# Router of a two-layer diffusion backbone: rows read ahead of their norm, weights folded into the router's columns

## The chip, the cores and the metric

One core of one Trainium2 chip runs the whole model once. The metric is the device time of one execution in microseconds. The engines named below are TensorE (PE), VectorE (DVE), ScalarE (ACT), GpSimd (POOL) and SyncE (SP), which only issues weight loads here.

## What is computed

Two layers over 512 latent and 256 context tokens, 1024 features, fp32. Each layer has a mixer (windowed attention, a short convolution and differential attention side by side), an output projection with a gated residual, and then an expert-choice mixture of experts (MoE), whose router is what the change touches. Cut to that part:

```python
def _rmsnorm(x, g):
    y = x * rsqrt(mean(x * x, axis=-1) + EPS)
    return y * g
...
hx2 = _rmsnorm(x, norm2[l]) * (1.0 + sc2) + sh2        # sc2, sh2 from the conditioning, one row per stream
x = x + g2 * _ec_moe(hx2, router[l], w_gate[l], w_up[l], w_down[l])
...
def _ec_moe(h, router, ...):                           # router: 1024 x 16 experts
    aff = softmax(h @ router)
    g, idx = top_k(aff over tokens, cap)               # 64 latent, 32 context tokens per expert
    ...
```

Layer 0 does this for latents and context (two streams with their own sc2, sh2), layer 1 for latents alone.

## The kernel before

Tokens are in blocks of 128: four latent blocks and two context blocks (NX = 4, nq = 6 in layer 0, 4 in layer 1). Every engine runs its own list of instructions in a fixed order written by hand, and semaphores tie the lists together. A wait holds back all that stands behind it on its engine.

The attention of a layer runs in steps, first the differential ones (kind D), then the windowed ones (kind W). A step passes through PE (scores), DVE (maximum), ACT (exponent), DVE (reciprocal and scaling), PE (transposes L1328), ACT (copies), PE (product with the values, L1357) and DVE (`mixed`, the copy L1903), each engine working on steps one to four apart. After the last D step's copy, POOL squares all the differential outputs (L809), which `sqd` takes.

The router stage follows. Block by block, PE does the output projection (`mixed_rows`, L1407: 16 matmuls of 128x512, which the trace shows as 32 records), DVE multiplies by the gate and adds the residual (L2066, L2067, then semaphore `x1`), ACT squares and takes the root (L1075, L1076, `ort`), DVE the reciprocal (L2073), ACT scales the row (L1079, `oxn`), PE transposes the normed row (`turned_rows`, L1423, `ot`), DVE and ACT apply scale and shift to four column tiles each (L2087, L1086, `od` and `oa`), PE multiplies by the router in four strips (`logit_parts`, L1435, `lp`), ACT copies the parts (L1092, `lc`) and PE adds them to the logits (`logits`, L1444, `lg`). PE does the router's part for block t in the middle of the projection of block t + 1. The normed row also goes to memory, from where the experts' tokens are gathered.

When the four latent blocks have logits, DVE forms the softmax (`shifted`, `affinities`), PE transposes it (`turn_lists`), and DVE picks the tokens eight at a time (`lists_in`, `best_eight` rounds 0 to 7), writes them out (`slots_out`), PE spreads them (`slots_across`) and DVE merges them (`latents_merged`, from L2036). In layer 0 this is woven into blocks 4 and 5, and in layer 1 all of it comes after the last block. Then POOL gathers the first expert's rows and the MoE starts. Its weights, 192 loads of 1 MB per layer, are issued by SP into slots that PE frees.

In layer 0 DVE also multiplies out the conditioning of layer 1 between these steps (`ahead_sums`, L1772).

## Time and profile before

| | |
|---|---|
| median of 3 runs | 1896.89 us (1892.24 to 1897.79) |
| the profiled execution, its own time | 1896.28 us |
| its span, first to last instruction | 1894.1 us |
| granted TensorE clock, mean | 0.973 |
| busy: PE, DVE, ACT, POOL | 1757.3, 784.9, 370.6, 230.5 us |
| layer 0: attention, output projection and router | 180 to 392, 395 to 506 us |
| MoE of layer 0, layer 1 | about 506 to 1015, 1414 to 1884 us |

Times in the trace count from the first instruction. The busy columns are sums over an engine. They do not say which engine a stretch waits for, which the chain of waits and the order of starts do.

### The profile page before, as it was taken

The page shows a single profiled execution, that of the slowest core. Times are in us where ns is not written, and L with a number is a line of the kernel's source. Part 1 is how long each engine was busy: PE and PEld are TensorE (multiplying, and loading weights), DVE is VectorE, ACT ScalarE, POOL GpSimd, SP SyncE. Part 2 cuts the span into 40 slices and gives each one's busy share as a digit, 9 for nine tenths or more (in the row PEclk, how much of TensorE's full clock was granted, in tenths as well). Part 3 has the DMA queues.
Part 4 walks back from the last instruction along what each step waited for, and adds up shares of the span by engine and source line. Part 5 has one row for each costly group of instructions (what it writes and reads, how often), then busy time and mean ns, then how long its engine had stood idle before and what let it go on. Part 6 is the DMA issues. An engine that isn't in the chain of part 4 may idle for free.

```text
span 1894.1 us, 30983 instructions
## 1 busy us (share of the span) xinstructions
PE 1757.3 (93%) x13252; PEld 906.9 (48%) x13252; DVE 784.9 (41%) x1636; ACT 370.6 (20%) x806; POOL 230.5 (12%) x315
## 2 busy tenths in 40 slices
PE   6999998999799999999999999999949999888896
PEld 3887467754344444444443886567423333222221
DVE  2895666648621111111112674765242332323233
ACT  3212455623200000000001313565210000000001
POOL 1000331011011212111111001410000000000000
PEclk7999999999899999999999999999969999999999
DMA  9553000076799999999998843002759999999996
GB/s 386 207 178 156 1 1 1 2 292 241 275 347 392 396 390 400 393 394 393 394 391 323 335 159 134 1 23 79 298 208 399 401 401 408 403 410 403 413 412 261
DMA packets 83074, 525.69 MB, mean 278 GB/s; under 512 B 11280, under 2 KB 13600, under 8 KB 24064
## 3 DMA queue, kind: packets, MB, share of 16 engines
q1 hardware_dynamic: 66096, 476.70, 62.7%
q0 software_dynamic: 14640, 46.81, 8.0%
q8 instruction: 105, 1.72, 0.4%
q10 hardware_dynamic: 2208, 0.26, 0.1%
q14 instruction: 25, 0.20, 0.0%
HBM read 506.94 MB, written 16.79 MB: 277 GB/s over the span
## 4 chain that ended last, share of the span: by engine, by line
PE 74%; DMA 16%; DVE 4%; ACT 3%; issue 1%; SPq 0%; POOL 0%; POOLq 0%; DVEq 0%; ACTq 0%
PE psum L1522 16%; PE psum L1516 9%; PE psum L1525 8%; PE psum L1407 7%; PE psum L1234 6%; PE psum L1192 6%; DMA arena<-in_w_up 6%; DMA ring<-in_w_up 6%; PE psum L1310 5%; PE psum L1357 2%; PE psum L1328 2%; PE psum L1284 2%; ACT arena L1036 2%; PE psum L1606 2%; PE psum L1268 1%
## 5 line engine op out<-in xcount | busy, mean ns | idle before, releaser
L1522 PE MATMUL psum<-ring,arena 128*32 128x512 f32 x1856 | 242.0, 593 | 0.0
L1516 PE MATMUL psum<-ring,arena 128*64 128x512 f32 x888 | 208.6, 604 | 21.6 <-DMA ring<-in_w_down 10.7
L1112 ACT ACTIVATE arena<-psum 128x768 f32<-128x768 f32 (+1 forms) x32 | 22.5, 704 | 904.0 <-PE psum L1525 462.4
L1516 PE MATMUL psum<-arena 128*64 128x512 f32 x648 | 150.8, 600 | 13.4 <-DMA arena<-in_w_down 7.6
L1525 PE MATMUL psum<-ring,arena 128*32 128x256 f32 x1856 | 142.7, 379 | 0.0
L1407 PE MATMUL psum<-ring,arena 128*128 128x512 f32 x320 | 142.6, 596 | 0.0
L1036 ACT ACTIVATE arena<-psum,smx 128x768 f32<-128x768 f32 (+4 forms) x160 | 119.0, 748 | 99.3 <-DVE smx L1887 98.9
L1516 PEld LDWEIGHTS psum<-ring,arena 128*64 128x64 f32 x888 | 58.6, 137 | 154.5 <-issue 111.2
L1887 DVE TENSOR_REDUCE smx<-psum 128x1 f32<-128x768 f32 (+4 forms) x160 | 115.8, 765 | 35.7 <-PE psum L1268 28.0
L1525 PEld LDWEIGHTS psum<-ring,arena 128*32 128x32 f32 x1856 | 60.3, 110 | 138.8 <-issue 138.8
L1522 PE MATMUL psum<-arena 128*32 128x512 f32 x960 | 125.2, 593 | 0.0
L805 POOL TENSOR_SCALAR arena<-arena,smx 128x768 f32<-128x768 f32 (+1 forms) x40 | 77.9, 1948 | 363.5 <-DVE smx L1948 363.5
L1234 PE MATMUL psum<-ring,arena 128*128 128x256 f32 x544 | 119.1, 379 | 0.0
L1310 PE MATMUL psum<-arena,ring 128*128 128x512 f32 (+1 forms) x288 | 117.4, 549 | 1.6 <-ACT arena L1045 1.5
L1192 PE MATMUL psum<-ring,arena 128*128 128x256 f32 x512 | 116.1, 387 | 1.9 <-ACT arena L972 1.9
L1755 DVE SCALAR_TENSOR_TENSOR arena<-ring 128x1024 bf16<-128x1024 f32 x96 | 111.6, 1221 | 6.5 <-DMA ring<-in_w_adat 6.4
L1234 PEld LDWEIGHTS psum<-ring,arena 128*128 128x128 f32 x544 | 102.6, 190 | 13.5
L1192 PEld LDWEIGHTS psum<-ring,arena 128*128 128x128 f32 x512 | 98.7, 195 | 15.6 <-DVE arena L1820 2.1
L2168 DVE TENSOR_TENSOR arena<-arena,psum 128x512 f32<-128x512 f32 x112 | 69.5, 683 | 79.9 <-PE psum L1606 79.9
L2159 DVE SCALAR_TENSOR_TENSOR arena<-psum,gcur,arena 128x512 f32<-128x512 f32 x15 | 11.3, 751 | 219.1 <-PE psum L1525 219.1
L1516 PEld LDWEIGHTS psum<-arena 128*64 128x64 f32 x648 | 42.2, 136 | 108.8 <-issue 77.2
L2129 DVE TENSOR_TENSOR arena<-psum,arena 128x512 f32<-128x512 f32 (+1 forms) x31 | 25.4, 821 | 159.9 <-PE psum L1525 114.5
(305 smaller groups left out, 2061.2 us busy)
## 6 DMA issues: line engine op xcount, KB each, us to landing
ring<-in_w_up SPq DMA_DIRECT2D x84, 1024.0 KB, 27.9
ring<-in_w_down SPq DMA_DIRECT2D x81, 1024.0 KB, 28.7
ring<-in_w_gate SPq DMA_DIRECT2D x78, 1024.0 KB, 28.5
arena<-in_w_gate SPq DMA_DIRECT2D x50, 1024.0 KB, 29.0
arena<-in_w_down SPq DMA_DIRECT2D x47, 1024.0 KB, 28.6
arena<-in_w_up SPq DMA_DIRECT2D x44, 1024.0 KB, 27.8
ring<-in_w_adat SPq DMA_DIRECT2D x32, 1024.0 KB, 7.3
ring<-in_w_in SPq DMA_DIRECT2D x18, 1024.0 KB, 19.5
```

Source lines behind the costliest of these rows:

```text
L805: pool.tensor_scalar(p0, p0, smx[:, 2, u % 8:u % 8 + 1], None, ALU.mult).then_inc(L["first"], 1)
L1036: act.activation(p, scored(st, x), ACT.Exp, bias=smx[:, 0, u % 8:u % 8 + 1], accum_out=smx[:, 1, u % 8:u % 8 + 1]).then_inc(L["exp"], 1)
L1192: ins = mm(dst, hT[:, k, toks(t)], slot(where[("winA", l)] + j, 8)[:, k, :], start=k == 0, stop=k == KD - 1)
L1234: ins = mm(dst, hT[:, k, toks(t)], slot(where[("winD", l)] + j, 8)[:, k, :], start=k == 0, stop=k == KD - 1)
L1310: ins = mm(bank(6, n), slot(where[("winC", l, tile)], 8)[:, k, cc * P:(cc + 1) * P], hT[:, k, t0:t0 + n], start=k == 0, stop=k == KD - 1)
L1407: ins = mm(bank(2 * (t % 2) + n), mixc(k)[:, toks(t)], slot(wo + k // 2, 2)[:, k % 2, n * 512:(n + 1) * 512], start=k == 0, stop=k == KD - 1)
L1516: ins = mm(psum[64 * n:64 * n + 64, b * 512:(b + 1) * 512], lhs(k), w[:, n * 512:(n + 1) * 512], start=k == 0, stop=k == KD - 1)
L1522: ins = mm(psum[r0:r0 + 32, b * 512:(b + 1) * 512], lhs(k)[:, 32 * g:32 * g + 32], w[:, n * 512:(n + 1) * 512], start=k == 0, stop=k == KD ...
L1525: ins = mm(psum[32 * j:32 * j + 32, (b + 1) * 512:(b + 1) * 512 + 256], lhs_c(k), w[:, j * 256:(j + 1) * 256], start=k == 0, stop=k == KD - 1)
L1755: stt(products[:, o % 3, :], long_slot(l, u % LONG_SLOTS)[:, j, :], 1.0, c_row(l, s), ALU.mult, ALU.mult, accum_out=mod[:, l, LONG_CHUNK + ...
L1887: dve.tensor_reduce(smx[:, 0, u % 8:u % 8 + 1], scored(st, x), axis=AX_X if st.kind == "W" else AX_XY, op=ALU.max, negate=True).then_inc(L ...
L2168: ins = tt(half, half, bank(sums_at(blk, h)), ALU.add)
```

## The change

The router reads rows ahead of their norm. Row t is transposed as soon as the residual is added (`x1`), not after the norm. DVE and ACT then only copy the transposed row (one copy of 128x512 each, in place of four operations each). The missing factors go elsewhere: the scale (1 + sc2) times norm2 is multiplied into the router's columns once per layer and stream (`scale_router`), the shift's part of the logits is a row of 16 numbers that PE computes once per layer and stream by 8 matmuls (`base_stream`), and the token's own factor and that row are applied to the logits in `shifted`. These two preparations are put in the attention, at the last D step and, for the context stream, the first W step. The projection is cut two tiles earlier, so that a block's transposes come after the next block's first two k, and `turn_lists` and `logits` move. On DVE the copy comes ahead of the `ahead_sums` and of the rounds of the list. The norm of the row itself is still written for the gather, behind the copy on ACT.

```diff
@@ conditioning row: which attention step carries it
+    def base_stream(l, st):
+        s = st.i - 4 * nq(l) + 1
+        return s if 0 <= s < (1 if l == DEPTH - 1 else 2) else None
@@ gpsimd
                     pool.wait_ge(*L(f"stx{t % 3}", 16 * (t // 3 + 1)))
+                    pool.wait_ge(*L("ot", t + 1))
                     pool.dma_start(o_x[t % 3], rows(t + 3)).then_inc(L[f"ox{t % 3}"], 16)
@@ scalar
+                act.wait_ge(*L("ot", t + 1))
+                if t >= 2:
+                    act.wait_ge(*L("lg", t - 1))
+                act.activation(o_h[t % 2][:, 4:8, :], bank(5).rearrange("p (k m) -> p k m", m=P), ACT.Copy).then_inc(L["oa"], 1)
                 act.wait_ge(*L("orc", t + 1))
                 act.activation(row_n(l, t), row_x(l, t), ACT.Copy, scale=stat[:, 2, t:t + 1]).then_inc(L["oxn"], 1)
                 if t == nq(l) - 1:
                     act.activation(rootx[:], eps[:], ACT.Exp)
-                act.wait_ge(*L("ot", t + 1))
-                if t >= 2:
-                    act.wait_ge(*L("lg", t - 1))
-                for k in range(4, 8):
-                    ins = act.activation(o_h[t % 2][:, k, :], bank(5, P, (k - 4) * P), ACT.Identity,
-                                         bias=mod[:, l, 24 + k, s:s + 1], scale=acol[:, l, 1, k, s:s + 1])
-                ins.then_inc(L["oa"], 1)
@@ tensor, values(st)
+                if base_stream(l, st) is not None:
+                    pe.wait_ge(s_mod, l + 1)
+                    pe.wait_ge(s_rout, 16)
+                    for k in range(KD):
+                        mm(psum[:, a0 + 256:a0 + 256 + NE],
+                           mod[:, l, 24 + k, base_stream(l, st):base_stream(l, st) + 1].broadcast_to([P, P]),
+                           rout[:, l, k, 0:NE], start=k == 0, stop=k == KD - 1)
@@ tensor, turned_rows(t)
-                pe.wait_ge(*L("oxn", t + 1))
+                pe.wait_ge(*L("x1", t + 1))
...
-                    ins = tr(bank(4, P, k * P), row_n(l, t)[:, k * P:(k + 1) * P], ident[:])
+                    ins = tr(bank(4, P, k * P), row_x(l, t)[:, k * P:(k + 1) * P], ident[:])
@@ vector
+            def scale_router():
+                dve.wait_ge(s_norm[1], l + 1)
+                plain = rout[:, l, :, 0:NE]
+                if not last:
+                    dve.tensor_reduce(sel_ctx, ident[:].rearrange("p (j e) -> p e j", j=4)[:, NE:2 * NE, :], axis=AX_X, op=ALU.add)
+                    dlink(dve, tt(rout[:, l, :, NE:2 * NE], plain, acol[:, l, 1, :, 1:2].broadcast_to([P, KD, NE]), ALU.mult))
+                tt(plain, plain, acol[:, l, 1, :, 0:1].broadcast_to([P, KD, NE]), ALU.mult)
@@ vector, mixed(st)
+                if base_stream(l, st) is not None:
+                    dve.tensor_copy(base_row[:, base_stream(l, st), :], psum[:, a0 + 256:a0 + 256 + NE])
+                    if base_stream(l, st) == (0 if last else 1):
+                        scale_router()
@@ vector, shifted(g)
-                dlink(dve, dve.tensor_reduce(affm[:, 0, b0:b1], lgt, axis=AX_X, op=ALU.max))
-                tt(aff[:, b0:b1, :], lgt, per_block(0, b0, b1), ALU.subtract).then_inc(L["asub"], 1)
+                for t in range(b0, b1):
+                    ins = stt(aff[:, t, :], lgt[:, t - b0, :], stat[:, 2, t:t + 1], base_row[:, stream(t), :], ALU.mult, ALU.add)
+                dlink(dve, ins)
+                dlink(dve, dve.tensor_reduce(affm[:, 0, b0:b1], aff[:, b0:b1, :], axis=AX_X, op=ALU.max))
+                tt(aff[:, b0:b1, :], aff[:, b0:b1, :], per_block(0, b0, b1), ALU.subtract).then_inc(L["asub"], 1)
```

On PE, the first place is layer 0's step from D to W: the rows from the scores of the third W step to the product of the first W step. Before, `L1284` to `L1296` are scores, `L1357` the values and `L1328` the transposes:

```order
141 L1284 MATMUL psum<-arena 128x256 x4
142 L1292 MATMUL psum<-masks,identb 128x128
143 L1296 MATMUL psum<-small 128x1
144 L1292 MATMUL psum<-masks,identb 128x128
145 L1296 MATMUL psum<-small 128x1
146 L1357 MATMUL psum<-ring,arena 64x128 x4
147 L1328 MATMUL psum<-ident,arena 128x128 x8
```

The same place now, where `L1359` are the new matmuls, `L1369` the values, `L1333` the transposes and `L1289` to `L1301` scores:

```order
147 L1359 MATMUL psum<-rout,mod 128x16 x8
148 L1369 MATMUL psum<-ring,arena 64x128 x4
149 L1333 MATMUL psum<-ident,arena 128x128 x8
150 L1289 MATMUL psum<-arena 128x256 x4
151 L1297 MATMUL psum<-masks,identb 128x128
152 L1301 MATMUL psum<-small 128x1
153 L1297 MATMUL psum<-masks,identb 128x128
154 L1301 MATMUL psum<-small 128x1
155 L1333 MATMUL psum<-ident,arena 128x128 x8
156 L1359 MATMUL psum<-rout,mod 128x16 x8
157 L1369 MATMUL psum<-arena 64x128 x8
```

Each of the two groups of eight stands directly ahead of a product with the values. Layer 1 has one group, at its last D step.

The second place is DVE in block 5 of layer 0, with its waits: the residual of the last block, the list's rounds 5 to 7 and the write-out. Before:

```order
488 L2066 TENSOR_TENSOR arena<-psum,arena 128x1024 [waits ox2,ring_free,dve_chain]
489 L2067 TENSOR_TENSOR arena<-arena 128x1024 [waits dve_chain]
490 L2012 MAX vals<-arena 48x8
493 L2073 RECIPROCAL stat<-stat 128x1 [waits ort,dve_chain]
494 L2012 MAX vals<-arena 48x8
502 L2024 TENSOR_SCALAR ipad<-idx 16x128
503 L2087 TENSOR_SCALAR arena<-psum,acol,mod 128x128 [waits lg,ot]
504 L2087 TENSOR_SCALAR arena<-psum,acol,mod 128x128 x3
505 L2036 COPY high<-psum 128x32 [waits rows]
```

and now:

```order
490 L2093 TENSOR_TENSOR arena<-psum,arena 128x1024 [waits ox2,ring_free,dve_chain]
491 L2094 TENSOR_TENSOR arena<-arena 128x1024 [waits dve_chain]
492 L2039 MAX vals<-arena 48x8
495 L2100 RECIPROCAL stat<-stat 128x1 [waits ort,dve_chain]
496 L2104 COPY arena<-psum 128x512 [waits lg,ot]
497 L2039 MAX vals<-arena 48x8
505 L2051 TENSOR_SCALAR ipad<-idx 16x128
506 L2063 COPY high<-psum 128x32 [waits rows]
```

The four operations that stood between the write-out and the merge are gone, and one copy stands ahead of rounds 6 and 7.

The third place is PE in block 5 of layer 0, where `turn_lists` now stands. Now, with `L1463` the transposes of the list and `L1447` the router's parts:

```order
574 L1435 MATMUL psum<-ident,arena 128x128 [waits oa,od,x1]
575 L1435 MATMUL psum<-ident,arena 128x128 x7
576 L1419 MATMUL psum<-ring,arena 128x512 x4
577 L1463 MATMUL psum<-ident,afft 48x128 [waits aff]
578 L1463 MATMUL psum<-ident,afft 48x128
579 L1447 MATMUL psum<-arena,rout 32x128 [waits od,li]
```

Before, the list's transposes stood after three k of this block's projection, ahead of L1423. Now they stand behind four k and the block's transposes, right ahead of L1447, which waits for DVE's `li`.

## Rows read from the trace of the kernel before

**Rows 1.** Windows by stage: us, busy and count per engine, PEclk, DMA share, GB/s

```profile
395.00:487.00 92.00, 92.00 (x329) 43.59 (x328) 61.23 (x125) 24.89 (x49) 10.18 (x20) 1.00 0.80 307
1500.00:1700.00 200.00, 187.19 (x866) 60.33 (x864) 62.47 (x105) 4.18 (x7) 10.85 (x22) 1.00 1.01 404
```

**Rows 2.** Timeline, end of layer 1's router stage: start, us, engine, line

```profile
1379.46 1.22 DVE L2067 TENSOR_TENSOR arena<-arena 128x1024 f32<-128x1024 f32 x1
...
1382.42 1.15 ACT L1079 ACTIVATE arena<-arena,stat 128x1024 f32<-128x1024 f32 x1 [0.23 <-DVE stat L2073]
1383.59 1.28 ACT L1081 ACT_TABLE_LOAD   x1
1383.63 1.97 PE L1423 MATMUL psum<-ident,arena 128*128 128x128 f32 x8 [3.82 <-ACT arena L1079]
...
1384.88 0.20 ACT L1081 ACTIVATE rootx<-eps 128x1 f32<-128x1 f32 x1
...
1387.06 1.08 PE L1435 MATMUL psum<-arena,rout 128*32 128x128 f32 x16 [1.46 <-DVE arena L2087]
1389.18 0.22 DVE L1981 TENSOR_REDUCE affm<-psum 128x4 f32<-128x64 f32 x1 [2.18 <-PE psum L1444]
```

**Rows 3.** Copies of 128x512 from PSUM: DVE's line L1725, then ACT's in the timeline

```profile
L1725 DVE COPY modrow<-psum x4: 692/692/692, 11.1 to 32.8; 128x512 f32<-128x512 f32 x4
```

```profile
1392.86 0.60 ACT L1101 ACTIVATE arena<-psum 128x512 f32<-128x512 f32 x1 [2.91 <-DMA normed_rows<-arena]
```

**Rows 4.** Timeline of DVE, layer 1: the merge of the lists

```profile
1405.37 0.19 DVE L2036 COPY high<-psum 128x32 f32<-128x32 f32 x1 [1.16 <-PE psum L1460]
...
1405.69 0.16 DVE L2038 TENSOR_TENSOR apart<-psum,high 128x16 f32<-128x16 f32 x1
```

**Rows 5.** Chain that ended last: PE matmuls with few columns

```profile
318.44 2.58 PE psum L1342 x24
...
424.86 0.13 PE psum L1444 x2
```

**Rows 6.** Timeline and chain, layer 0, from the last D step to W

```profile
303.12 1.13 PE L1284 MATMUL psum<-arena 64*128 64x256 f32 x8 [1.91 <-ACT arena L1036]
...
304.44 0.78 PE L1357 MATMUL psum<-ring,arena 128*64 128x128 f32 x8
...
306.04 2.75 POOL L809 TENSOR_TENSOR arena<-ring 128x1536 f32<-128x1536 f32 x1 [8.65 <-DVE ring L1903]
...
306.88 2.19 DVE L1954 TENSOR_SCALAR arena<-arena,smx 128x512 f32<-128x512 f32 x1
...
309.39 1.28 DVE L1887 TENSOR_REDUCE smx<-psum 128x1 f32<-128x513 f32 x2
```

```profile
313.22 0.84 DVE smx L1887
```

**Rows 7.** Windows of the same place

```profile
305.00:308.00 3.00, 3.00 (x15) 2.42 (x14) 2.25 (x5) 2.30 (x6) 1.96 (x1) 0.50 0.00 0
322.00:325.00 3.00, 3.00 (x21) 2.43 (x20) 1.59 (x6) 0.00 (x0) 0.00 (x0) 0.50 0.00 0
```

**Rows 8.** Timeline, layer 1, from the last D step to W

```profile
1249.76 1.53 PE L1357 MATMUL psum<-ring,arena 128*64 128x128 f32 x24
...
1251.71 1.89 POOL L809 TENSOR_TENSOR arena<-ring 128x1024 f32<-128x1024 f32 x1 [7.91 <-DVE ring L1903]
...
1254.21 1.28 DVE L1887 TENSOR_REDUCE smx<-psum 128x1 f32<-128x513 f32 x2
```

**Rows 9.** Timeline of DVE, end of layer 0's router stage

```profile
477.30 0.42 DVE L2001 COPY arena<-psum 48x256 f32<-48x256 f32 x1 [0.78 <-PE psum L1451]
...
487.59 1.23 DVE L2066 TENSOR_TENSOR arena<-psum,arena 128x1024 f32<-128x1024 f32 x1 [0.44 <-DVE arena L2015]
...
495.15 1.37 DVE L2087 TENSOR_SCALAR arena<-psum,acol,mod 128x128 f32<-128x128 f32 x4
496.44 0.18 DVE L2036 COPY high<-psum 128x32 f32<-128x32 f32 x1
```

More of the change, by code:

```diff
@@ L206, in build_program @@
     acol = sb("acol", [P, DEPTH, 2, KD, 2])
+    base_row = cs[:, 0, :].rearrange("p (s e) -> p s e", s=2)
+    sel_ctx = cs[:, 1, 0:NE]
     lamr = arena[:, 0:LAMBDAS]
@@ L1443, in logits @@
                     pe.wait_ge(*L("asub", 1))
-                mm(bank(6, NE, t * NE), lgpart[t % 2], sel[:], start=True, stop=True).then_inc(L["lg"], 1)
+                mm(bank(6, NE, t * NE), lgpart[t % 2], sel[:] if t < NX else sel_ctx, start=True, stop=True).then_inc(L["lg"], 1)
             def turn_lists(g):
@@ L1466, in _ @@
                         pe.wait_ge(*L("x1", i - 1))
-                    if i == NX + 1:
-                        mixed_rows(i, range(0, 3))
-                        turn_lists(0)
-                        mixed_rows(i, range(3, 4))
-                    else:
-                        mixed_rows(i, range(0, 4))
+                    mixed_rows(i, range(0, 2))
                 else:
@@ L1479, in _ @@
                 if i < nq(l):
-                    mixed_rows(i, range(4, 6))
+                    mixed_rows(i, range(2, 4))
+                if i == NX + 1:
+                    turn_lists(0)
                 if i >= 1:
@@ L1483, in _ @@
                 if i < nq(l):
-                    mixed_rows(i, range(6, 8))
+                    mixed_rows(i, range(4, 6))
                 if i >= 1:
                     logits(i - 1)
+                if i < nq(l):
+                    mixed_rows(i, range(6, 8))
             if last:
@@ L2073, in _ @@
                 dve.reciprocal(stat[:, 2, t:t + 1], stat[:, 1, t:t + 1]).then_inc(L["orc"], 1)
-                if not last and 1 <= t < NX:
-                    ahead_sums(2 * t - 1)
+                dve.wait_ge(*L("ot", t + 1))
+                if t >= 2:
+                    dve.wait_ge(*L("lg", t - 1))
+                dve.tensor_copy(o_h[t % 2][:, 0:4, :], bank(4).rearrange("p (k m) -> p k m", m=P)).then_inc(L["od"], 1)
+                if not last and t < NX:
+                    if t >= 1:
+                        ahead_sums(2 * t - 1)
+                    ahead_sums(2 * t)
                 if t == NX:
@@ L2082, in _ @@
                     slots_out(0)
-                dve.wait_ge(*L("ot", t + 1))
-                if t >= 2:
-                    dve.wait_ge(*L("lg", t - 1))
-                for k in range(4):
-                    ins = ts(o_h[t % 2][:, k, :], bank(4, P, k * P), acol[:, l, 1, k, s:s + 1],
-                             mod[:, l, 24 + k, s:s + 1], ALU.mult, ALU.add)
-                ins.then_inc(L["od"], 1)
-                if not last and t < NX:
-                    ahead_sums(2 * t)
                 if t == NX:
```

## The prediction

> **What bounds the kernel now.** I read the windows by stage first. In the projection of layer 0 PE is busy for all 92.0 us of 92 [rows 1], so there the norm's chain through ACT and DVE is already hidden, and transposing a row sooner buys nothing until PE runs out of projection. In layer 1's MoE the DMA share is 1.01 while PE has idle time (187 of 200 us) [rows 1]: that stage is bound by weight loads. Its slots are full before it begins, and loads go on when PE frees one, so whatever moves its start moves its end by as much.
>
> Then the timeline at the ends of the two router stages, where PE has nothing left. In layer 1 the last `x1` comes at 1379.46 + 1.22 = 1380.7, but PE transposes only at 1383.63, having waited 3.82 us for ACT's scaled row, and the router's parts start at 1387.06 [rows 2]. From there one chain of single operations leads to the gather. That is where the change can gain. In layer 0 the last block's end is shared with the picking of tokens on DVE, which is the longer chain [rows 9].
>
> Last, the attention, where the new preparations go. There PE, DVE and ACT take turns and each step waits for the one before, so an operation put on the turn is paid in full.
>
> **The change, part by part.** All shifts below are against the trace.
>
> *Layer 1, end of the router.* The transposes start at 1380.7 instead of 1383.63. The root on ACT ends 0.23 us before 1382.42, at 1382.2 [rows 2]. DVE does its reciprocal and then a copy of 128x512, 0.69 us [rows 3], so `od` at about 1383.0. ACT's copy, 0.60 us [rows 3], gives `oa` at 1382.8. PE's parts run from 1383.0 to 1384.1 (1.08 us [rows 2]), 4.0 us earlier. But the parts' copy on ACT is behind more: after 1382.8 come the scaled row, 1.15, the table load, 1.28, and its small activation, 0.20 [rows 2], together 2.6, so it can start at 1385.5. Before, it started when the parts were done, at 1387.06 + 1.08 = 1388.1. The gain is 2.7 us and not 4.0: the table load is late next. `shifted` then has four more operations of 16 columns, 0.16 each [rows 4], so at most 0.64. They don't wait for one another, so I take 0.5. Net -2.2 us. With the DMA argument above it reaches the end whole.
>
> *Layer 0, the block in front of the last.* PE loses nothing on blocks 0 to 3: 92.0 us for six blocks [rows 1] is 15.3 a block, so two of its eight k are about 3.4 us (the rest of it is transposes and router parts), and `x1` needs only 2.5 us of DVE after the block before (two operations of 1.23 [rows 9]). `turn_lists` moves from three k into block 5 to behind four k and the transposes: 1.7 for a k and about 0.9 for eight transposes (1.97 at half clock [rows 2]), 2.6 us later. So DVE's L2001, at 477.30 [rows 9], goes to about 479.9. Two things hang on it. PE's parts, now the next instruction, wait for `li`, that is for L2001's 0.42 and two hops: 0.5 us of PE lost, once. And DVE's rounds 0 to 4 end later. Before, DVE took from 477.30 to 487.15 (0.44 ahead of 487.59 [rows 9]), 9.85 us, with the block's four operations, 1.37, and a wait for their transposes in it. Without these it is under 8.5, I take 7.8: they end about 487.7, still covered by PE, which now ends near 488.0. The last residual thus starts 0.45 later than 487.59 [rows 9].
>
> *Layer 0, the last block.* DVE gets a copy of 0.69 ahead of rounds 6 and 7, so the write-out ends 0.45 + 0.69 = 1.1 later, at 496.25 instead of 495.15 [rows 9]. What is taken away, L2087's 1.37 us, lay over the two products of `slots_across` on PE, which alone take 1.16 us from DVE's last write to DVE's next read [rows 4]. So the merge starts at 496.25 + 1.16 = 497.4 instead of 496.44: +1.0. The context's parts stand behind the same products on PE, and its `shifted` has two more operations: also about +1.0. I take +1.0 us. Bounds: 0 if the list's start is not the limit and the clock is still full when PE comes to the products, +1.8 if the residual is late by DVE's rounds as well.
>
> *Preparations, price of one group.* Eight fp32 matmuls are 16 records, with 128x128 weights and 16 moving columns. The nearest row is L1342, 24 records in 2.58 us, 0.107 each [rows 5]: 16 x 0.107 = 1.7 us. The lower bound is L1444, 2 records in 0.13 [rows 5], 1.0 us; at half clock the group costs up to 3.4. The Trainium skill, in "TensorE: Matmul & The Clock Gate", Part 1, gives about 62 ns per small matmul without hardware decode, which would make the group an estimated 1.0 us. I go by L1342, whose weights are new each time, as here.
>
> *Layer 0, attention.* The first group stands ahead of the product at 304.44, with which the clock falls: PEclk is 0.50 from 305 to 308 [rows 6, 7]. 0.5 us of it runs at full clock, the other 1.2 take 2.4, and the product behind it is at half clock too, so it ends at 308.5 instead of 305.2. POOL's squares wait for DVE's copy of it. They went from 306.04 to 308.79, DVE's L1954 beside them took 2.19 us and ended with them, and the reduction could start at 309.39, 0.6 after POOL's end [rows 6]. Now POOL starts about 309.2 and ends 311.95, and the reduction starts at 312.55: +3.15 us. The second group stands ahead of the next product; PE's scores and transposes are ahead of it, and it ends that product at about 314.6 (three stretches of about 1.0 to 1.4 for scores, transposes and product, and 1.7 for the group, from 309.5). DVE then does the copy of 16 columns, the sum over the identity, and the two scalings of 128 elements in front of its usual copy, together 0.95: 16 columns take 0.16 [rows 4] and 512 take 0.69 [rows 3], so 128 about 0.28 in between, twice, and 0.4 for the two small ones. Then come that copy, about 0.3, and reciprocal and two scalings, about 1.2: the next reduction starts at 317.1 instead of 313.22 [rows 6]. Layer 0 loses 3.9 us. The clock's fall at this place is of this execution; without it, it is 3.7 by the same steps. What waits behind DVE's wait is its reciprocal and with it the next transposes, so nothing gives it back: the steps are a closed circle.
>
> *Layer 1, attention.* One group ahead of the product at 1249.76 [rows 8], at full clock: 1.7. DVE's copy and one scaling add 0.45 in front of the copy that POOL waits for. POOL goes from 1251.71 to 1253.9, ends at 1255.8, and the reduction at 1254.21 [rows 8] goes to 1256.4: +2.2 us.
>
> **Sum.** +3.9 +2.2 +1.0 -2.2 = +4.9 us. On the profiled execution's own 1896.28 that is 1901.2. That execution is 0.6 below the median of the runs, 1896.89, so I say 1901.3 for the measured median. With a group at 1.0 us, three are 2.1 us cheaper, and 2.8 with the one at half clock: +2.1 us (1899.0). With layer 0's end at its bound of 0 as well it is +1.1, and at its +1.8, with the group at 1.7, +5.7 (1902). About 0.3% (5.7 us) is what a measurement of this kernel tells from no change, so this is still "same".
>
> **Rivals.**
>
> *Preparations hidden (25%).* PE had waited 1.91 us just before the step at 303.12 [rows 6], and if the groups fall into such gaps they cost only what DVE adds, about 0.6 each time: 1.8 us for the three. Against it: the gaps lie ahead of scores that wait for ACT, and the groups stand behind scores. It gives 1.8 + 1.0 - 2.2 = +0.6: 1897.5.
>
> *Slower: the clock (20%).* The granted clock was 0.50 again from 322 to 325 [rows 7], a microsecond after L1342's 2.58 us of two-column matmuls [rows 5]. The groups are of that kind. Each further stretch of 3 us at half clock in a PE-bound piece costs 1.5. One on top of the sum gives 1902.8, and this decides from there; three give 1905.8. Against it: PE's activity around the groups rises, not falls. The Trainium skill's page "TensorE: Matmul & The Clock Gate", Part 1, says that a monitor sets the clock by how busy PE has been, which leaves both ways open.
>
> *Faster (6%).* PE transposes at 1380.7 and in layer 0 at 490, so its clock might stay up into the MoE's start. If the preparations are hidden as above but for 0.6 us, layer 1 gains its full 4.0 - 0.5, layer 0's end gains the 1.37 of L2087 and each MoE starts with 3 us more at full clock (1.5 each), that is 0.6 - 3.5 - 1.4 - 3.0 = -7.3: 1889.6. It needs all but the clock of one MoE to come true to reach 1891.2, and rows 2 show the table load in its way.
>
> **Numbers.** Forecast 49%, own range 1898.5 to 1903.5. The whole range must hold 8 in 10: 1895.5 (the hidden case less 2 of scatter; the three runs span 5.5 us) to 1906. Above 1902.6, 0.3% over the median, lie most of the clock case and a fifth of the forecast: 0.26. Below 1891.2: 0.06. Between: 0.68.
>
> **What would show it.** Right: the new matmuls at about 1.7 us a group at full clock; DVE's scaling late next to POOL's squares, and the W steps 3 to 4 us later in layer 0 and 2 in layer 1; a PE wait of about 0.5 us for L2001's successor; the parts of the last block in layer 1 about 2.5 us after `x1` and ACT's copy of them behind the table load. Wrong: groups of 1.0 us or less, a W phase that starts where it did, or a layer 1 gather more than 3 us sooner after the projection's end.

## The result and the profile after

The changed kernel takes 1901.29 us, the median of seven runs (1899.14 to 1902.93). The kernel before, run again beside it, takes 1896.14 us, also of seven (1891.88 to 1897.79). The ratio is 1.0037, with a 95% interval from 1.0026 to 1.0048, so the change costs between 5 and 9 us. The profiled execution of the changed kernel took 1899.14 us, with a span of 1897.3 us. That of before took 1896.28, with a span of 1894.1.

TensorE's busy time went from 1757 us (the page of before) to 1763, while VectorE's and ScalarE's both went down. The page of the changed kernel, part 1:

```profile
PE 1763.3 (93%) x13300; PEld 912.1 (48%) x13300; DVE 782.4 (41%) x1623; ACT 359.5 (19%) x776; POOL 230.4 (12%) x315
```

Two spans can't be subtracted to find the cause, since both executions carry scatter from elsewhere. The first W step of layer 0 came 4.5 us earlier in the execution after (scores at 291.5 us instead of 296.0), although all code ahead of it is the same; PEclk in the first 30 us was 1.00 there and 0.80 before. So I cut the span at instructions that both programs have and compare the pieces. Four of them hold the change. The attention pieces go from the first scores of the W steps to the products that make the gate rows; the router pieces go from the projection's first product to the first product of the experts. Times are from the first start of the line in question. The starts are rounded to 0.1 us, so a piece can be 0.1 us off (the router of layer 0 is +1.87 by unrounded starts):

| piece (us) | before | after | difference | forecast |
|---|---|---|---|---|
| attention, layer 0 | 95.9 | 99.5 | +3.6 | +3.9 |
| router, layer 0 | 110.2 | 112.0 | +1.8 | +1.0 |
| attention, layer 1 | 74.5 | 79.2 | +4.7 | +2.2 |
| router, layer 1 | 96.1 | 93.7 | -2.4 | -2.2 |

The sum is +7.7. With the start's -4.5 and what little the other pieces differ (layer 0 from its first expert to layer 1's W steps +1.4, layer 1's experts -1.4) it makes the +3.2 of the two spans.

**Layer 0, from D to W.** Timeline of the changed kernel, the rows that answer [rows 6] (start, us, engine, line):

```profile
298.66 1.14 PE L1289 MATMUL psum<-arena 64*128 64x256 f32 x8 [1.91 <-ACT arena L1044]
...
299.90 3.48 PE L1359 MATMUL psum<-rout,mod 128*128 128x16 f32 x16
...
303.31 1.12 PE L1369 MATMUL psum<-ring,arena 128*64 128x128 f32 x8
304.37 1.97 PE L1333 MATMUL psum<-ident,arena 128*128 128x128 f32 x8
...
304.94 2.75 POOL L816 TENSOR_TENSOR arena<-ring 128x1536 f32<-128x1536 f32 x1 [12.02 <-DVE ring L1927]
304.96 3.01 DVE L1978 TENSOR_SCALAR arena<-arena,smx 128x512 f32<-128x512 f32 x1
...
308.29 1.28 DVE L1898 TENSOR_REDUCE smx<-psum 128x1 f32<-128x513 f32 x2
...
308.68 1.86 PE L1359 MATMUL psum<-rout,mod 128*128 128x16 f32 x16
```

L1359 is the new group. The first one takes 3.48 us and the product of values behind it (L1369, 0.78 us before) 1.12. POOL's squares wait for VectorE's copy of that product, VectorE's scaling L1978 runs beside them for 3.01 us and ends 0.3 us after them. From the scores to the reduction is 9.63 us (308.29 - 298.66), where it was 6.27 in [rows 6]. The second group takes 1.86. The granted clock explains the two lengths. Windows of the changed kernel (us, busy and count of PE, PEld, DVE, ACT, POOL, then PEclk), which answer [rows 7]:

```profile
301.00:304.00 3.00, 3.00 (x18) 2.96 (x19) 0.29 (x1) 1.18 (x4) 0.00 (x0) 0.50 0.00 0
308.00:311.00 3.00, 3.00 (x34) 2.97 (x34) 1.56 (x3) 2.00 (x6) 0.00 (x0) 1.00 0.03 8
1252.00:1259.00 7.00, 7.00 (x49) 6.63 (x46) 2.21 (x7) 1.45 (x4) 0.29 (x1) 0.52 0.01 2
```

Half clock, 1.2 GHz, at the first group; full clock, 2.4 GHz, at the second. The last row is layer 1: there too the clock fell, which it did not before. Chain that ended last of the changed kernel in layer 1, the place of [rows 8]:

```profile
1252.11 3.13 PE psum L1359 x16
1255.24 2.79 PE psum L1369 x24
...
1258.05 0.17 DVE cs L1917
1258.22 0.20 DVE rout L1911
...
1258.73 2.15 DVE arena L1978
```

The reader sees the group at half clock (3.13), the product behind it at half clock (2.79 for 1.53 in [rows 8]), and then two small operations of VectorE ahead of everything else, 0.17 and 0.20.

**Layer 1, end of the router.** Timeline of the changed kernel, answering [rows 2]:

```profile
1386.67 1.22 DVE L2094 TENSOR_TENSOR arena<-arena 128x1024 f32<-128x1024 f32 x1
...
1387.95 1.09 PE L1435 MATMUL psum<-ident,arena 128*128 128x128 f32 x8 [1.07 <-DVE arena L2094]
...
1389.52 0.69 DVE L2104 COPY arena<-psum 128x512 f32<-128x512 f32 x1
...
1390.27 0.65 PE L1447 MATMUL psum<-arena,rout 128*32 128x128 f32 x16 [1.22 <-DVE arena L2104]
1390.95 1.28 ACT L1093 ACT_TABLE_LOAD   x1
...
1392.24 0.20 ACT L1093 ACTIVATE rootx<-eps 128x1 f32<-128x1 f32 x1
1392.35 0.26 ACT L1097 ACTIVATE modrow<-psum 128x128 f32<-128x128 f32 x1
...
1393.31 0.66 DVE L2006 SCALAR_TENSOR_TENSOR aff<-psum,stat,cs 128x16 f32<-128x16 f32 x4 [3.09 <-PE psum L1456]
```

From the residual's second operation to the shift it is 6.64 us (1393.31 - 1386.67); before it was 9.72 [rows 2]. PE's parts are done at 1390.92, but ScalarE copies them at 1392.35: 1.4 us are lost behind the table load, as forecast. The two copies of 128x512, 0.69 on DVE and 0.58 on ACT, are as long as [rows 3] had them.

**Layer 0, end of the router.** Timeline of the changed kernel, PE and then DVE; the latter answers [rows 9]:

```profile
474.63 1.09 PE L1435 MATMUL psum<-ident,arena 128*128 128x128 f32 x8 [0.23 <-DVE arena L2094]
...
479.89 0.65 PE L1447 MATMUL psum<-arena,rout 128*32 128x128 f32 x16 [0.51 <-DVE arena L2028]
...
484.14 3.68 PE L1419 MATMUL psum<-ring,arena 128*128 128x512 f32 x8
```

```profile
479.42 0.42 DVE L2028 COPY arena<-psum 48x256 f32<-48x256 f32 x1 [2.52 <-PE psum L1463]
...
487.92 1.23 DVE L2093 TENSOR_TENSOR arena<-psum,arena 128x1024 f32<-128x1024 f32 x1 [0.62 <-DVE arena L2042]
...
492.11 0.69 DVE L2104 COPY arena<-psum 128x512 f32<-128x512 f32 x1
...
497.24 0.19 DVE L2063 COPY high<-psum 128x32 f32<-128x32 f32 x1 [1.16 <-PE psum L1472]
```

PE waits 0.51 us for the lists, as forecast, and before that 0.23 for a residual, which was not forecast.

The last residual (L2093) starts 0.1 us after PE's last projection product, which ends at 487.82. VectorE's rounds had ended 0.62 us before it. In the kernel before it was the same: PE ended at 487.50, the residual started at 487.59, and the rounds had ended 0.44 us before it [rows 9]. PE's row there:

```profile
483.80 3.70 PE L1407 MATMUL psum<-ring,arena 128*128 128x512 f32 x8
```

So PE sets the start of the last residual in both kernels. Counted from the projection's first product, PE ends 1.25 us later than before (93.17 for 91.92 us). The two waits are 0.74 of it. The other 0.5 lies in no wait that the trace shows.

### The profile page after: what moved, and what is told of

The parts are those of the page before. It is cut to its first block, busy times and chain, and to the rows that moved or that the text cites. A ratio compares the mean times of both kernels' runs of the same rounds, so it can differ in the third digit from the quotient of the medians.

```text
span 1897.3 us, 31042 instructions
## 1 busy us (share of the span) xinstructions
PE 1763.3 (93%) x13300; PEld 912.1 (48%) x13300; DVE 782.4 (41%) x1623; ACT 359.5 (19%) x776; POOL 230.4 (12%) x315
## 4 chain that ended last, share of the span: by engine, by line
PE 74%; DMA 16%; DVE 5%; ACT 3%; issue 1%; SPq 0%; POOL 0%; POOLq 0%; DVEq 0%; ACTq 0%
PE psum L1533 16%; PE psum L1527 9%; PE psum L1536 8%; PE psum L1419 7%; PE psum L1239 6%; DMA ring<-in_w_up 6%; DMA arena<-in_w_up 6%; PE psum L1315 5%; PE psum L1197 5%; PE psum L1369 3%; PE psum L1333 2%; PE psum L1289 2%; PE psum L1617 2%; ACT arena L1044 2%; PE psum L1273 1%
## 5 line engine op out<-in xcount | busy, mean ns | idle before, releaser
L1197 PEld LDWEIGHTS psum<-ring,arena 128*128 128x128 f32 x512 | 97.3, 192 | 15.1 <-DVE arena L1831 2.1
```

What stands on the lines that cost most here:

```text
L1197: ins = mm(dst, hT[:, k, toks(t)], slot(where[("winA", l)] + j, 8)[:, k, :], start=k == 0, stop=k == KD - 1)
```

## The experiments

**Theory 1:** the loss is the preparations in the two attentions; the router stages together cost or give less than a microsecond. **Theory 2:** part of their price is a fall of TensorE's clock at the group. The **rivals:** the preparations are hidden, and the code around the routers costs the time; or VectorE pays and not TensorE. Eleven more kernels were run, and the changed one once more.

Ratios are to runs of the kernel before beside them. Its medians lay between 1893 and 1895 us beside the experiments and at 1896.14 beside the changed kernel, and 0.001 is 1.9 us. "Changed, again" and c4 are one execution each and have no ratio. "Half clock" is the time at PEclk 0.50 within the attention piece, layer 0 and layer 1.

| kernel | ratio (95%) | attention 0 | router 0 | attention 1 | router 1 | half clock 0, 1 | sum of differences |
|---|---|---|---|---|---|---|---|
| before | 1 | 95.9 | 110.2 | 74.5 | 96.1 | 7, 0 | |
| changed | 1.0037 (1.0026-1.0048) | 99.5 | 112.0 | 79.2 | 93.7 | 7, 7 | +7.7 |
| changed, again | | 99.5 | 112.0 | 76.6 | 93.5 | 7, 0 | +4.9 |
| a1 no preparations | 1.0004 (0.9993-1.0015) | 95.9 | 112.0 | 74.5 | 93.6 | 3, 0 | -0.7 |
| a2 preparations only | 1.0038 (1.0021-1.0056) | 99.4 | 110.2 | 76.6 | 96.0 | 7, 0 | +5.5 |
| a3 groups only | 1.0057 (1.0044-1.0071) | 101.6 | 110.2 | 78.8 | 95.9 | 14, 7 | +9.8 |
| a4 wide groups | 1.0017 (1.0005-1.0029) | 100.2 | 110.2 | 76.4 | 96.0 | 10, 0 | +6.1 |
| c1 groups in gaps | 1.0027 (1.0018-1.0036) | 99.4 | 112.1 | 77.2 | 93.7 | 10, 3 | +5.7 |
| c2 and table first | 1.0025 (1.0016-1.0035) | 99.4 | 112.9 | 77.1 | 92.7 | 10, 3 | +5.4 |
| c3 layer 1 new | 1.0015 (1.0005-1.0025) | 96.3 | 113.5 | 75.5 | 92.9 | 7, 0 | +1.5 |
| c4 lists early | | 99.5 | 112.2 | 76.6 | 93.7 | 7, 0 | +5.3 |
| d1 sums on VectorE | 1.0004 (0.9994-1.0013) | 96.0 | 112.3 | 74.5 | 94.0 | 3, 0 | +0.1 |
| d2 and table first | 1.0000 (0.9991-1.0008) | 97.3 | 112.3 | 74.5 | 92.8 | 10, 0 | +0.2 |
| d3 layer 1 only | 0.9986 (0.9977-0.9994) | 96.3 | 110.2 | 74.5 | 92.8 | 7, 0 | -2.9 |

The pieces are of one profiled execution each. They repeat to 0.1 or 0.2 us where the code in them is the same and the clock behaves alike. They tell more than the totals, whose intervals are 2 us and wider.

### Which part costs: a1, a2, a3

a1 leaves out the preparations, so its logits have neither norm weights nor the shift and other tokens are chosen:

```
 def values(st):
-    if base_stream(l, st) is not None: ... 8 products of mod and rout
 def mixed(st):
-    if base_stream(l, st) is not None: copy; scale_router()
 def logits(t):
-    ... sel[:] if t < NX else sel_ctx
+    ... sel[:]
```

> The changed kernel without the preparations in the attention: no products of shift and router, no copies of them out of PSUM, no scaling of the router's columns (the logits are left unscaled by the norm weights and get another shift, so other tokens are chosen). Theory 1 (the loss is the preparations' time, about 7 us in the two attentions by the traces, and the router stages come to about -0.5 to +0.3 together): 1893.5 to 1896.5 us, no slower than the kernel before. Rival (the preparations were hidden or would have been, and the router stages or the code around them cost the 5 us): 1899 to 1902 us, as the changed kernel.

Measured: 1.0004; both attentions are exactly as long as before, the router stages as in the changed kernel.

a2 is the kernel before with the lines that a1 took away (the router is then scaled twice, so its logits are others):

> The kernel before with the preparations alone added: three groups of eight small products, their three copies, the scaling of the router (its router stages are the old ones, so the columns are scaled twice). Theory 1 (a group lies on TensorE's path for its length, and the clock falls with it): +6 to +8 us, 1902 to 1904 us. Forecast's own price: +6.1 us. Rival (hidden): within 1 us of before.

Measured: 1.0038, which is the change's whole loss; the attentions +3.5 and +2.1, the routers 0.

a3 is a2 with the products alone, nothing of VectorE's:

> The kernel before with the three groups of eight small products on TensorE alone, nothing of it read. Theory 1 says that TensorE pays, not VectorE: the same +6 to +8 us less at most 1 us. Rival (VectorE's copies and the scaling of the router make the softmax late): +3 us or less, and a2 well above it.

Measured: 1.0057, more than a2 although it does less. The attention pieces show why: 14 us at half clock in layer 0 instead of 7, and 7 in layer 1 instead of none. So TensorE pays nearly all of it, and the clock moves the price by microseconds. VectorE's share can be read where the clock did the same: in layer 1 it is 0.4 us with the fall (79.2 in the changed kernel, 78.8 in a3) and 0.2 without (76.6 in a2, 76.4 in a4 below, which has no work of VectorE's either). "Hidden" falls: a2 is not within 1 us of before. That the code around the routers costs the loss falls with a1.

### Is it the few columns? a4, and the changed kernel again

```
-    mm(psum[:, a0 + 256:a0 + 256 + NE], mod[...].broadcast_to([P, P]), rout[:, l, k, 0:NE], ...)
+    mm(psum[:, a0 + 256:a0 + 384], mod[...].broadcast_to([P, P]), ident[:], ...)
```

> As a3, but each product has 128 moving columns (the identity) in place of the router's 16, into free columns of the same bank; nothing of it is read. Theory 2 (the clock falls because a stretch of products of 16 columns leaves the array nearly idle): the granted clock stays at 1.00 through the groups, they take 16 x about 0.11 to 0.22 us, and the kernel is at most as slow as a3 although it does more. Rival (the fall of the clock in both attentions at the group is chance, or the loss is mere length): the clock behaves as in a3 and the kernel is 0 to 5 us slower than a3.

Measured: 1.0017. Chain that ended last of a4, layer 1, from the group on:

```profile
1253.87 1.89 PE psum L1359 x16
1255.76 1.49 PE psum L1369 x24
```

At full clock a group of 128 columns takes 1.89 us, one of 16 columns 1.80 (below). The columns cost next to nothing: what takes 0.11 us a record is there with 16 columns as well. The expectation of theory 2 in layer 0 fails: the wide group did not keep the clock up, with 10 us at half clock there. But the rival's fails too: it had a4 0 to 5 us slower than a3, and over the runs a4 is 6.7 us faster (medians 1897.43 and 1904.10), with intervals that don't touch. The profiled execution of a4, at 1900.71 us, was the slowest of its eleven. Whether the number of columns has a part in the falls is therefore open: the traces show falls with both widths, and the runs favour the wide one.

Nothing is changed in the next one; it is the changed kernel in another execution:

> The changed kernel itself, one more profiled execution. In its first trace layer 1's attention took 79.2 us, with 6.8 us at half clock from the group on; a2, a4 and c4, whose attention of layer 1 has the same group, took 76.4 to 76.6 us with none. Theory 2 (the group makes a fall possible, the single execution decides): layer 0's attention at 99.5 us again; layer 1's at 76.5 us without or about 79 us with half clock, and nothing in between. Rival (the fall belongs to the program, since its work is at the same times in each execution): 79.2 us with 6.8 us at half clock again.

Measured: layer 1's attention 76.6 us, no fall. Chain that ended last at the place shown above:

```profile
1254.73 1.80 PE psum L1359 x16
1256.53 1.48 PE psum L1369 x24
...
1258.72 2.15 DVE arena L1978
```

The same program takes 3.13 + 2.79 us for group and product in one execution and 1.80 + 1.48 in another, 2.6 us apart. So whether layer 1's clock falls is decided in the single execution. Over all the traces of this study, of nine with the group in layer 1's attention four had a fall there (changed, a3, c1, c2); of the five without a group (before, a1, d1, d2, d3) none had. That speaks for the group as a condition; nine against five is not enough to call it shown. In layer 0 falls come in every trace, with and without groups. Their length around the first group's place differs: 7 us at half clock in all six traces with a group there (changed, twice, a2, a3, a4, c4), and in the eight others 3 us in five (two of them c1 and c2 below, with the group just ahead of that place), none in two and 7 in one (d2). In a4 the fall began at 300.1 us, 3.9 ahead of the group at 303.97, so there the group didn't bring it; d2, with no group there, has its fall at the same place of the piece. The count speaks for the group and is no proof.

### Can it be hidden? c1, c2, c3

c1 makes the groups at the end of a step of TensorE's loop, ahead of a wait:

```
+    if base_made(l, i) is not None:           # i = 4 nq + 7; layer 0's first: 4 nq + 1
+        pe.wait_ge(mix of the last product)
+        for k in range(KD): mm(psum[:, 3840:3840 + NE], mod[...], rout[:, l, k, 0:NE], ...)
```

> The changed kernel with its three groups of small products moved by one or a few steps, to places where TensorE stands idle in the trace before: layer 0's first into the 1.91 us before the step at 303.12 us, its second and layer 1's into the 1.68 and 1.67 us in which ScalarE changes its function table (333.24 and 1275.89 us). All results as in the changed kernel. Theory 1 (the groups' price was where they lay): 4 to 6.5 us faster than the changed kernel, 1894.5 to 1897.5 us, within 2 us of the kernel before. Theory 2 with it: the granted clock stays where it was in the kernel before. Rival (the preparations cost what they cost wherever they lie, since the wait behind them is VectorE's and ScalarE's chain): 1899 us or more.

Measured: 1.0027, 5 us above before; theory 1 had expected 4 to 6.5 us under the changed kernel. It is 2 us under by the ratios, whose intervals overlap, and by the pieces +5.7 beside +7.7 and +4.9 in the two traces of the changed kernel. A gain over it isn't shown. Chain that ended last of c1 in layer 1, at the gap in which ScalarE changes tables:

```profile
1276.52 0.30 DVE arena L1935
1276.82 0.25 issue
1277.07 1.93 PE psum L1393 x16
1278.99 1.40 PE psum L1294 x12
```

The gap was 1.67 us, but in this program the group waits for VectorE's copy (L1935) out of its bank, so it begins 0.58 us into it and takes 1.93: the scores start 2.50 us after the last product (1278.99 - 1276.49), 0.8 more than the gap. In layer 1 that and VectorE's scaling cost 1.0 us where the clock stayed (c3), 2.7 where it fell. In c1 it fell right behind both of the groups that lie in a table change. Windows of c1:

```profile
331.00:335.00 4.00, 4.00 (x30) 3.40 (x28) 1.56 (x2) 1.79 (x5) 0.00 (x0) 0.57 0.01 4
...
1280.00:1284.00 4.00, 4.00 (x36) 3.44 (x34) 1.56 (x2) 2.38 (x6) 0.00 (x0) 0.57 0.00 0
```

(The group of layer 0 ended at 330.34, 0.7 us ahead of the first of these rows, that of layer 1 at 1278.99, 1.0 ahead of the second.) c2's clock did the same in both places, but in c3, with the same group in layer 1, it stayed up. A gap on TensorE is no free room if the work that fills it must first wait.

c2 adds a new order of ScalarE at the last block of each layer:

```
+    if t == nq(l) - 1: act.activation(rootx[:], eps[:], ACT.Exp)      # table load first
     act.activation(lgpart[t % 2], bank(7, ...), ACT.Copy)
+    if t == nq(l) - 1: row_scaled()                                   # the row last
```

> c1, and at the last block of each layer ScalarE loads the exponential's table first, then copies the logit parts, and scales the row last. Theory: in layer 1 the copy at 1392.35 us begins at about 1391.4, the choice of tokens and the gather come about 0.9 to 1.3 us earlier, in layer 0 nothing or up to 0.5 us: 1 to 1.5 us under c1. Rival (the row that is scaled and stored later holds up the gather): no gain, and the gather waits for the store of the rows.

Measured: layer 1's router 1.0 us shorter (92.7), layer 0's 0.8 longer (112.9): theory and rival are both right, each in one layer. Timeline of POOL in layer 0 of c2:

```profile
499.99 0.53 POOL L840 DMA_DIRECT2D normed_rows<-arena  x1 [8.64 <-ACT arena L1097]
500.51 0.20 POOL L860 COPY gidx<-iT 64x1 uint32<-64x1 uint32 x1
501.02 0.99 POOL L871 DMA_INDIRECT arena<-normed_rows,gidx  x1 [0.31 <-POOL gidx L860]
```

POOL stands at the store of the late row and the gather stands behind it; in c1 it was issued at 499.60.

c3 was to keep layer 0 as before and take layer 1 from c2:

> Layer 0 as in the kernel before; layer 1 as in c2: one group, in the gap at 1275.89 us, copies without norm in the router, table first. Theory 1: layer 1's router end gives 2.15 us and the new order of ScalarE 0.9 to 1.3 us more, nothing is paid: 1891 to 1892.5 us, 2.5 to 3.5 us faster than before. Rival (the gain at the router is given back in the experts, which wait for their weights): within 1 us of before, with the gather earlier and the first products of the experts not.

Measured: 1.0015. Layer 1's router gave 3.2 us, but layer 0's took 3.3 more, and this was the experiment's own fault: my VectorE program ran the rounds 6 and 7 behind the copy for the parts instead of ahead of it. Timeline of DVE in c3:

```profile
491.61 1.37 DVE L2147 TENSOR_SCALAR arena<-psum,acol,mod 128x128 f32<-128x128 f32 x4 [2.37 <-PE psum L1457]
492.89 0.41 DVE L2070 MAX8 vals<-arena 48x8 f32<-48x256 f32 x1
```

VectorE waits 2.37 us for transposes and then works 1.37 with ready rounds behind both. Of these 3.7 us the router stage shows 3.3: what VectorE waits in front of the picking of tokens is paid nearly in full.

### Layer 0's router: c4

```
+    if i == NX + 1: turn_lists(0)        # ahead of the turned rows
     turned_rows(i - 1)
     mixed_rows(i, range(2, 4))
-    if i == NX + 1: turn_lists(0)
```

> The changed kernel with the turn of the first lists in layer 0 ahead of the turned rows instead of behind the next four products. Theory: TensorE's 0.51 us wait before the parts at 479.9 us goes, and the end of layer 0's router comes 0.3 to 0.6 us earlier. Rival (the wait is VectorE's load of work, not the place of the turn): the wait only moves, to the residual of the next block.

Measured: the router stage 112.2 us, not shorter. Timeline of PE in c4:

```profile
475.68 0.40 PE L1463 MATMUL psum<-ident,afft 128*48 128x128 f32 x2 [0.90 <-DVE afft L2017]
```

The wait of 0.51 is gone and one of 0.90 us for the affinities has come. The rival was right that the wait only moves, though not to the residual: in block 4 VectorE has shift, residual and affinities one behind the other, and PE, which now turns rows after two of eight k, comes too early for whichever is last.

### Made elsewhere: d1, d2, d3

```
+ # VectorE, ahead of its wait for the projection's first block
+ dve.memset(ones, 1.0)
+ for r in streams:
+     tt(base_part, plain, mod[:, l, 24:32, r:r + 1].broadcast_to([P, KD, NE]), ALU.mult)
+     dve.tensor_reduce(base_sum[:, r, :], base_part (e outside, k inside), ALU.add)
+ ...                                                    # then the scaling of the router
+ # TensorE, after the first parts
+ mm(bank(6, n, 256), ones, base_sum, start=True, stop=True)
+ # VectorE, ahead of the second block's copy
+ dve.tensor_copy(base_row, bank(6, n, 256))
```

> The changed kernel with the shift's product made another way and in another place: VectorE multiplies router and shift and sums over the eight chunks while it waits for the first block of the projection (12.6 us idle before its first residual), and TensorE needs one product with a tile of ones (2 records of about 0.1 us) for both streams instead of 16 or 32 records in the attention; the scaling of the router stands there too. Results as in the changed kernel. Theory 1 (the price is TensorE's groups in the attention, 3.5 us in layer 0 and 2.1 us in layer 1, more where the clock falls): both attentions as long as before (95.9 and 74.5 us), the router stages as in the changed kernel (+1.8 and -2.4 us): 1892 to 1895 us, within 1.5 us of before. Rival (the preparations cost the same wherever they are made, as they seemed to when moved into the gaps): 1897.5 us or more.

Measured: 1.0004, both attentions back to the length of before. Timeline of DVE and then of PE in layer 1 of d1:

```profile
1320.51 0.23 DVE L2074 TENSOR_TENSOR modrow<-rout,mod 128x128 f32<-128x128 f32 x1
1320.77 0.37 DVE L2075 TENSOR_REDUCE cs<-modrow 128x16 f32<-128x128 f32 x1
1321.17 0.29 DVE L2079 TENSOR_TENSOR rout<-rout,acol 128x128 f32<-128x128 f32 x1
1332.90 1.22 DVE L2090 TENSOR_TENSOR arena<-psum,arena 128x1024 f32<-128x1024 f32 x1 [11.43 <-PE psum L1415]
```

```profile
1341.05 0.40 PE L1490 MATMUL psum<-cs 128*128 128x16 f32 x2
```

The preparations of layer 1 take VectorE about 1 us, and after them it still waits 11.43. The one product costs PE 0.4, and router 1 is 0.3 longer here than in the changed kernel (94.0 for 93.7).

d2 adds c2's order of ScalarE in layer 1 alone:

> d1, and in layer 1 alone ScalarE loads the exponential's table ahead of the last parts' copy and scales the last row behind it. By the traces of c1 and c2 layer 1's router stage gets 1.0 us shorter (93.7 to 92.7 us) and layer 0's does not change: 1 us under d1. Rival: the gather waits for the later store of the row, no gain.

Measured: layer 1's router 92.8, 1.2 under d1, as expected; over the totals 1.0000 and 1.0004 can't be told apart.

d3 has d2's layer 1 and layer 0 wholly as before:

> Layer 0 wholly as in the kernel before, layer 1 as in d2. c3 was meant to be this, but its VectorE also ran the last selection rounds of layer 0 behind the copy for the parts instead of ahead of it, and layer 0's router stage was 3.3 us longer (113.5 for 110.2 us); here the order is the old one. Theory: layer 0's stages at 0, layer 1's attention at 0, its router stage at -3.4 us: 1890 to 1891.5 us, 3.0 to 3.8 us faster than before. Rival (the experts of layer 1 wait for their weights and give it back): within 1 us of before.

Measured: 0.9986, with an interval from 0.9977 to 0.9994; 1891.16 us beside 1893.27. It is faster than both kernels, by 1 to 4 us over before. Expected were 3.0 to 3.8 us; the medians give 2.1, and the interval reaches 4. Layer 0's router is at 110.2 again, so c3's 3.3 us were the order. Timeline of the last block in layer 1 of d3:

```profile
1380.14 1.28 ACT L1095 ACT_TABLE_LOAD   x1
1380.50 0.65 PE L1452 MATMUL psum<-arena,rout 128*32 128x128 f32 x16 [1.22 <-DVE arena L2126]
1381.44 0.20 ACT L1095 ACTIVATE rootx<-eps 128x1 f32<-128x1 f32 x1
1381.55 0.26 ACT L1107 ACTIVATE modrow<-psum 128x128 f32<-128x128 f32 x1
```

The copy follows the parts by 0.4 us (1381.15 to 1381.55), where the changed kernel lost 1.4. Layer 1's experts kept the gain: their first product to the end is 479.1 us, as in the other kernels (478.4 to 479.6; the one profiled execution of before had 480.3).

## Why the prediction was right

The forecast was 1901.3 us, +4.9; measured were 1901.29 us, +5.15 by the medians and +7 by the ratio. That the two times agree to 0.01 us is luck. The sum gives 1901.2 on the profiled execution and 1901.8 on the median of three runs that I started from (1896.89 + 4.9), and I wrote a number in between; the median of before then came out 0.75 lower, at 1896.14. The sum agrees with the second trace of the changed kernel (+4.9), in which layer 1's clock stayed up. By its steps:

- **The price of a group** was right: 1.7 us forecast, 1.80 and 1.86 measured at full clock. The Trainium skill ("TensorE: Matmul & The Clock Gate", Part 1) names about 62 ns per small matmul with hardware decode off, which makes an estimated 1.0 us. The traces do not agree for these records: 1.80 / 16 is 0.11 us with 16 columns, and 1.89 / 16 is 0.12 with 128.
- **Layer 0's attention** was right in size, +3.6 for +3.9, but partly by luck. The first reduction came 3.36 us later against the scores, forecast 3.15, because the clock was at half over the whole first group and not for two thirds of it. The next reduction, forecast 3.9 later, was 4.8: it came at 313.59, which against the scores (303.12 before [rows 6], 298.66 after) is 14.93 us, where it was 10.10. PE's transposes between the two groups (L1333) took 1.97 us at half clock, where my steps had about 1.0 for them. Then 1.2 us came back, since the fall of the clock at 322 [rows 7] was missing from the execution after: the W step in which it lay is 5.45 us from scores to scores before and 4.19 after. Both have 7 us at half clock in the whole piece. The 3.7 us that I named for a clock that stays up are not spelled out and no trace shows them: the clock fell around the first group in all six traces that have it there.
- **Layer 1's attention** was right where the clock stayed (+2.1 for +2.2) and 2.6 us too low where it fell. That was the rival "slower: the clock", put at 20%, and it did come in one of two executions of the changed kernel. Its size there was nearer two of the 1.5 us steps than one.
- **Layer 1's router** was right in size, -2.4 for -2.2, and in its reason, the table load that is late next. d2 shows this by taking the table load out of the way: 92.8 us for d1's 94.0. With d3's layer 1 the gain is 3.3 us instead of 2.4.
- **Layer 0's router** was mis-sized: +1.0 forecast, +1.8 measured, at the bound that I had named. The term for the block in front of the last (0.45 us) failed. I had "`x1` needs only 2.5 us of DVE after the block before" and left out that shift and maximum stand ahead of it, now 0.66 + 0.22 + 0.22 us, which made PE wait 0.23. The residual of the last block was 1.26 us later and not 0.45. It was late because PE was, and not by the rounds on DVE, which is what my upper bound stood for. Of PE's 1.25 us, 0.51 was forecast, 0.23 is this wait, and 0.5 stays unexplained. c4 shows that the place of the turned lists is not the cause: without its wait PE waits as long for VectorE's affinities (0.90 us for 0.51 + 0.23). The copy ahead of rounds 6 and 7 was right, 0.69.
- **"Preparations hidden"** (25%) is refuted by a2. Even in gaps they weren't free (c1), since a group had to wait there for VectorE's copy out of its bank (its start was 0.58 us late).
- **"Faster"** did not come, and d3 shows how much of it was there: 3.3 us in layer 1, with the table load out of the way and the preparations elsewhere.
- **The clock's answer** stays open. The Trainium skill ("TensorE: Matmul & The Clock Gate", Part 1) says that a monitor sets the clock by how busy PE has been. In the two traces of the changed kernel PE did the same work with the same waits up to the group of layer 1 (from 60 us ahead of the layer's first W scores to the group, the starts agree to 0.01 us), and the clock fell in one and not in the other. What decides between them no trace here shows.

## What to carry to other kernels

Work that is moved off a chain must go where its engine waits with nothing shared: here 0.9 us on VectorE under the projection left both attentions as long as before, while 1.8 us of TensorE and 0.5 of VectorE in a softmax whose engines take turns cost 2.1, and still 1.0 in a gap of 1.67 us, a third of which the group itself had to wait. Many small products with weights of their own cost by the product and not by the column, so sum on VectorE first and broadcast with one product. If an execution's clock can fall, compare pieces between two instructions that both programs have, and look at more than one execution before a clock goes into the account.

## What the runs showed of the hardware

- An fp32 product with new 128x128 weights took 0.11 us per record with 16 moving columns and 0.12 with 128 (1.80 and 1.89 us for 16 records, f1 and a4).
- The same program had about 7 us at half clock in layer 1's attention in one execution and none in another, worth 2.6 us; the profiled execution with less work (a3) had 14 us at half clock in the two attentions more than the one with more work (a2), and its pieces sum to 4.3 us more. The medians differ by 4.2 us too (1904.10 and 1899.92); that the clock is the reason there is likely, but only one execution of each has a trace.
- A table load of ScalarE took 1.28 us and the small activation behind it 0.20 wherever it stood; only its place ahead of or behind the copy mattered (1.0 us from c1 to c2, 1.2 from d1 to d2, in layer 1).
